# A wait for the cumulated gates set three slots later, and the products of one piece in another order

**Profile.** How to read it: one execution, slowest core, us unless ns; L and a number is a source line. 1 busy time by engine, 2 the same in 40 slices (tenths; PEclk the granted TensorE clock), 3 DMA queues, 4 the chain that set the end, 5 groups by cost and what they waited for, 6 DMA issues and landing times.

```text
span 567.2 us, 10336 instructions
## 1 busy us (share of the span) xinstructions
PE 548.2 (97%) x4136; PEld 401.6 (71%) x4136; DVE 254.0 (45%) x720; ACT 125.9 (22%) x325; POOL 84.1 (15%) x78
## 2 busy tenths in 40 slices
PE   7999799999989999999999999999999999999995
PEld 4889799998769999999886557545555454444441
DVE  3499967787567766663111145331111121222112
ACT  3102113436544222412000126011111111111101
POOL 0022901100122444450032000000000000000000
PEclk9999989999999999999999999999999999999999
DMA  9985514443043333445959908799999999999982
GB/s 273 317 303 201 186 69 150 150 149 116 34 150 103 119 123 122 147 167 195 411 214 411 422 18 298 309 424 418 419 422 420 419 420 420 420 421 420 419 360 79
DMA packets 41472, 150.85 MB, mean 266 GB/s; under 512 B 6300, under 2 KB 8908, under 8 KB 29004
## 3 DMA queue, kind: packets, MB, share of 16 engines
q1 hardware_dynamic: 40640, 149.51, 67.8%
q10 hardware_dynamic: 780, 0.62, 0.3%
HBM read 149.07 MB, written 1.05 MB: 265 GB/s over the span
## 4 chain that ended last, share of the span: by engine, by line
PE 85%; DMA 6%; DVE 4%; issue 2%; ACT 1%; SPq 0%; POOL 0%; DVEq 0%; POOLq 0%; ACTq 0%
PE piece L1773 11%; PE sum_ps L599 8%; PE score L599 7%; PE piece L1849 7%; PE piece L1826 7%; PE sum_ps L1773 7%; PE piece L1907 5%; DMA gates<-in_w_e_up_dram 5%; PE score L652 4%; PE piece L670 4%; PE outT_ps L652 4%; PE piece L1771 3%; PE value_ps L1773 2%; PE score L1654 2%; PE sum_ps L1771 1%
## 5 line engine op out<-in xcount | busy, mean ns | idle before, releaser
L629 DVE COPY work<-score 128x256 f32<-128x256 f32 x8 | 3.4, 425 | 59.7 <-PE score L622 59.7
L629 DVE COPY work<-sum_ps 128x256 f32<-128x256 f32 x8 | 3.4, 425 | 58.0 <-PE sum_ps L622 58.0
L1773 PE MATMUL piece<-mid,expert 128*128 128x128 f32 x240 | 28.9, 275 | 0.0
L1826 PE MATMUL piece<-mid,stream 128*128 128x256 f32 x128 | 28.4, 381 | 0.5 <-DVE mid L1115 0.5
L1773 PEld LDWEIGHTS piece<-mid,expert 128*128 128x128 f32 x240 | 27.9, 192 | 0.5 <-issue 0.5
L1849 PE MATMUL piece<-mid,stream 128*128 128x256 f32 x128 | 28.0, 379 | 0.0
L1826 PEld LDWEIGHTS piece<-mid,stream 128*128 128x128 f32 x128 | 24.1, 190 | 3.9 <-issue 0.7
L588 DVE COPY work<-stream 128x256 f32 x56 | 12.6, 289 | 31.4 <-issue 31.4
L1849 PEld LDWEIGHTS piece<-mid,stream 128*128 128x128 f32 x128 | 24.2, 190 | 3.3
L670 PE MATMUL piece<-work 64*128 64x512 f32 x52 | 25.8, 615 | 0.3 <-ACT work L661 0.3
L826 POOL TENSOR_TENSOR early<-work,mid 128x512 f32<-128x512 f32 x8 | 10.9, 1363 | 87.7 <-ACT mid L1011 87.7
(11 more groups left out here) (417 smaller groups left out, 1314.3 us busy)
## 6 DMA issues: line engine op xcount, KB each, us to landing
stream<-in_w_in_dram SPq DMA_DIRECT2D x10, 2048.0 KB, 8.0
early<-in_w_e_gate_dram SPq DMA_DIRECT2D x11, 1024.0 KB, 18.2
early<-in_w_e_down_dram SPq DMA_DIRECT2D x11, 1024.0 KB, 27.3
expert<-in_w_in_dram SPq DMA_DIRECT2D x5, 2048.0 KB, 7.9
mid<-in_w_e_gate_dram SPq DMA_DIRECT2D x9, 1024.0 KB, 14.6
stream<-in_w_e_down_dram SPq DMA_DIRECT2D x8, 1024.0 KB, 23.2
expert<-in_w_e_up_dram SPq DMA_DIRECT2D x7, 1024.0 KB, 13.9
early<-in_w_e_up_dram SPq DMA_DIRECT2D x7, 1024.0 KB, 26.0
```

The costliest lines, as they stand in the source:

```text
L1773: ins = pe.matmul(out, w_part[:, k, :], h_part[:, k, :], start=(k == 0), stop=(k == 3))
L1826: ins = pe.matmul(ps[:, SEQ * half:SEQ * half + SEQ], w[:, k, P * ch:P * ch + P], hT[:, k, :], start=(k == 0), stop=(k == KD - 1))
```

**Starting point.**

| what | before |
|---|---|
| time, median of three runs | 568.92 us |
| the profiled execution: time, span | 568.97 us, 567.2 us |
| TensorE (PE) busy in the span | 548.2 us (97%) |
| VectorE (DVE) busy | 254.0 us (45%) |
| ScalarE (ACT) busy | 125.9 us (22%) |
| GpSimd (POOL) busy | 84.1 us (15%) |
| mean granted TensorE clock | 0.992 |

**Task.**

```python
h = rmsnorm(x)                                   # 256 x 1024
aq, ak, av, ao, ai, af, bq, bk, bv, cq, ck, cv, gates = split(h @ w_in)
# A: mLSTM, 4 heads; lf = log_sigmoid(af + bias), b = cumsum(lf); dmat = b_t - b_s + ig_s
# B: chunked attention, 8 heads of 64: bq, bk = rmsnorm per head, softmax(q k^T + bias) v
# C: differential attention, 4 heads: two softmaxes subtracted, RMSNorm per head
y = sig(g0) * (ha @ w_br[0]) + sig(g1) * (hb @ w_br[1]) + sig(g2) * (hc @ w_br[2])
x = x + y @ w_o
x = x + hier_moe(rmsnorm(x))                     # top group, then top 2 of its 8 experts
```

**Change tried.** TensorE's wait for the copy of the cumulated gates moves from slot `IG + 3` = 9 to slot `U0` = 12. For a quartered piece that follows an unquartered norm piece, TensorE computes the first of the piece's own products, the head sums, and the second own product ahead of the shared products, and then waits for the exponential of those head sums; ScalarE makes logarithm and exponential ahead of its copy of the shared products.

```diff
 # ScalarE, slot i
-                    if i in quartered:
+                    heads_first = i - 1 in norm_pieces and i - 1 not in quartered
+                    if i in quartered and not heads_first:
                         q = quartered.index(i)
                         act.wait_ge(shared_done, q + 1)
...
                         act.activation(rs_w[j % 2], rs_w[j % 2], ACT.Exp, scale=-0.5).then_inc(rs_ready, 1)
+                    if i in quartered and heads_first:
+                        q = quartered.index(i)
+                        act.wait_ge(shared_done, q + 1)
+                        if q >= 2:
+                            act.wait_ge(z_ready, q - 1)
+                        act.copy(shared_of(i)[:, 0:3 * P], shared_bank(i)[:, 0:3 * P]).then_inc(shared_read, 1)
 # TensorE, head_sums(i)
                         if shared_bank(i) is sum_ps:
-                            pe.wait_ge(shared_read, sum(p <= i for p in quartered))
+                            pe.wait_ge(shared_read, sum(p < i or p == i and i - 1 in quartered for p in quartered))
                         pe.matmul(sum_ps[:, :], c("blocks"), sq[j % 2], start=True, stop=True).then_inc(ss_done, 1)
 # TensorE, slot i
-                    if i == IG + 3:
+                    if i == U0:
                         pe.wait_ge(ig_v_step, 8)
                     unit_steps(i)
...
+                            heads_first = i - 1 in norm_pieces and i - 1 not in quartered
+
+                            def own_products():
+
+                                pe.wait_ge(bank_free[i % 2], freed(i - 2))
+                                product(ps[:, 0:P], quarter(i, 0, 1), h[1][0])
+                                if heads_first:
+                                    head_sums(i)
+                                if i == IG - 1:
+                                    pe.wait_ge(bank_free[IG % 2], freed(IG - 2))
+                                    input_gates()
+                                product(ps[:, P * (2 - swap):P * (3 - swap)], quarter(i, 1, 1), h_sums[:, 3])
+
+                            if heads_first:
+                                own_products()
                             if shared_bank(i) is sum_ps:
-                                pe.wait_ge(rs_ready, sum(p <= i - 2 for p in norm_pieces))
+                                pe.wait_ge(rs_ready, sum(p <= i - 2 + heads_first for p in norm_pieces))
                             product(shared_ps[0], quarter(i, 0, 0), h[0][0])
...
                             product(shared_ps[2 - swap], quarter(i, 1, 0), h_sums[:, 2]).then_inc(shared_done, 1)
-                            pe.wait_ge(bank_free[i % 2], freed(i - 2))
-                            product(ps[:, 0:P], quarter(i, 0, 1), h[1][0])
-                            if i == IG - 1:
-                                pe.wait_ge(bank_free[IG % 2], freed(IG - 2))
-                                input_gates()
-                            product(ps[:, P * (2 - swap):P * (3 - swap)], quarter(i, 1, 1), h_sums[:, 3])
+                            if not heads_first:
+                                own_products()
...
                             product(ps[:, 3 * P:4 * P], s2, h_sums[:, 1])
-                            head_sums(i)
+                            if not heads_first:
+                                head_sums(i)
```

**Effect.** The edit saved 1.2% of the run time.

| what | after |
|---|---|
| time, median of four runs | 562.26 us (561.99 to 563.53) |
| the kernel before, runs beside it | 569.27 us (568.83 to 570.72) |
| ratio, 95% interval | 0.9877 (0.9853 to 0.9901) |
| the profiled execution: time, span | 562.31 us, 560.5 us |
| mean granted TensorE clock | 0.998 |

The kernel became 7.0 us faster. The forecast was 564.0 with a range of 562.6 to 565.4, so the median lay 0.3 us under the range. In the two profiled executions most of the gain, 4.9 us, lies where TensorE no longer waits for the copy of the cumulated gates, and 1.5 us more lie where its clock held behind the moved stop.

A forecast was written before the change was run, and what follows sets the result against it. The prediction took TensorE, with its standstills and its clock afterwards, to bound the kernel. From 568.9 us it took 5.0 for the first edit and about 0 for the second: 564.0 us, range 562.6 to 565.4.

The forecast's parts named there:

- What sets the pace: Around the change TensorE's back-to-back products set the time; its standstills and its clock afterwards count, so the first gain lasts.
- The wait for the cumulated gates: Slots 9 to 12: moving the wait gains 3.83 + 1.58 - 0.35, about 5.0 us.
- a new stop of 0.35 us: Piece 9: TensorE stops after its first product for the second weight sum, about 0.35 us, taken off the gain.
- TensorE's stop for the last keys of attention unit B: Slot 20: the 2.39 us wait becomes some 2.3 us inside piece 19, moving but staying as long.
- the slow matmuls after it move with it: about 0: Behind the stop moved from slot 20 to piece 19: slow matmuls follow it there too, so about 0 gained.
- the low end of the range: Piece 19: the clock holds through the moved wait, giving 562.6 us.
- The path to slower: Pieces 9 to 12 wait for VectorE's sums; piece 19's stop, some 4 us, adds to slot 20's: 572.9 us, chance 0.03.

The follow-up runs named there:

- the first edit: Kernel before with only TensorE's wait for the cumulated gates moved from slot 9 to slot 12: 563.41 us, ratio 0.9895.
- the second edit: Kernel after with the wait for the cumulated gates put back to slot 9, leaving only piece 19's new order: 567.66 us, ratio 0.9984.

**Why the prediction was right on the first edit and wrong on the clock behind the second stop.**

- **What sets the pace.** The prediction said that TensorE does, and that time saved by removing a stop there is not lost again later. Right: none of TensorE's later waits grew, and the wait for the last expert weights stayed at 1.3 us.
- **The wait for the cumulated gates: 5.0 us. Right, and the main cause of the gain.** TensorE used to stand still in slot 9 until VectorE had copied the cumulated gates, and now asks for that copy in slot 12, where it is long done. The forecast took 3.83 us of standing still and 1.58 us of slow matmuls behind it, less a new stop of 0.35 us for VectorE's second weight sum of piece 9. The new stop measured 0.28 us (the prediction's own rows give 0.29: 68.04 less 66.86 and a product of 0.89), the matmuls of piece 9 ran at full speed, and the stretch from the end of slot 8 to the start of piece 10 became 4.9 us shorter (12.03 to 7.10). That four weight-sum operations of VectorE stand ahead of the copy is so in the trace, though the rows cited show one of them. With that wait moved alone, the order of piece 19 as before, a profiled execution whose clock fell behind the second stop just as it did in the kernel before had a span 5.0 us shorter (562.2 against 567.2), and the median of six runs was 563.41 us against 569.15.
- **TensorE's stop for the last keys of attention unit B: moved, not shortened. Right.** The forecast had TensorE wait some 2.3 us inside piece 19, for ScalarE's exponential, instead of 2.39 us at slot 20, for the keys themselves. It waits 2.24 us; the exponential is late because ScalarE is in its softmax until 157.55; from the start of piece 19 to the scores of slot 20 it was 9.66 us and is 9.71.
- **The step that failed: "the slow matmuls after it move with it: about 0", and with it the low end of the range.** In the profiled execution the clock did not fall behind the moved stop, which gave another 1.5 us. The prediction named this case, as the low end, but put that end at 562.6 us, where its own terms give 568.9 - 5.0 - 1.6 = 562.3. And it took as one fixed outcome what differs from execution to execution. The unchanged kernel, run six more times, took 563.92 us (561.85 to 565.08), and in its profile the clock averaged 0.55 for 3.7 us behind the same 2.24 us stop, at a cost of 1.6 us; a second fall and a wait in its first 12 us cost 1.4 us more. The median of all ten runs is 563.5 us, inside the range: that the first four runs had their median below it was luck, as far as these ten show. The first edit alone spreads the same way, from 561.79 to 565.53.
- **So of the 7.0 us measured some 5.0 us come from the wait, and most of the rest goes with the clock.** Between the two profiled executions, whose spans differ by 6.7 us, it is 4.9 us from the wait, 1.5 from the clock behind the second stop and 0.3 from the first microseconds; for the runs without a profile this split is not shown. Nor was it shown that the second edit has any lasting worth: with it alone the time was 567.66 us against 569.15, ratio 0.9984 with an interval that reaches 1.0, and the ten runs with both edits have a median of 563.5 us against 563.41 with the first alone. Mean clocks of 0.997 or more, which in the profiles without the stop at slot 9 go with a clock that held behind the second stop, were seen in 8 of 16 runs with both edits (ten as they are, six with the stop reached 1.79 us later) and in 5 of 12 with the first alone (six and six); a lower mean does not say where the clock fell, and these counts do not tell the orders apart.
- **The path to slower** (VectorE's sums stopping TensorE in pieces 9 to 12, the new stop at piece 19 added to the old one at slot 20) did not come about: the sums stopped TensorE for 0.28 us, and at slot 20 no stop was left.

The Trainium skill, in "TensorE: Matmul & The Clock Gate", section "Part 1: The HAM clock gate", says of the slow matmuls at a kernel's start that their number is "run-variable" for the same kernel. Behind a stop inside the kernel the two profiles of the kernel after differ in the same way: none behind the 2.24 us stop in one, a stretch of 3.7 us at 0.55 in the other.

**What to carry to other kernels.**

Price a stop of TensorE as two terms: the time it stands still (2.24 us in both profiles of the kernel after), and the slow matmuls that may follow, which cost 1.6 us in one of them and nothing in the other; give the second a share of the runs, and let the range reach from none of it to all of it. When a wait moves from one place to another with the same length, expect nothing from it; to gain, put work into it: one more 0.89 us product in front of the moved stop cut it to 1.36 us, shortened the stretch around it from 9.71 to 8.82 us and brought the kernel to 561.64 us. A wait that only guards a buffer against later use, as TensorE's wait for the copy of the cumulated gates did, belongs at that use, not where it is first possible, above all where the engine that fulfils it has other work queued ahead.

**What the runs showed of the hardware.**

Three things were not expected. A stop of 2.24 us was followed by matmuls at full speed in one execution and by 3.7 us at a granted clock of 0.55 in another of the same kernel. The fall need not come with the end of the stop: in the kernel before it came 0.3 us ahead of the end of the stop at slot 9 (70.4 against 70.69) and 0.6 us behind that of the stop at slot 20 (169.4 against 168.79); behind the second stop it came 0.9 us later with the first edit alone, and 1.4 us later in the second profile of the kernel after. What decides in an execution whether the clock falls stays open. And one such fall, 1.6 us here, is 0.3% of the kernel's time: ten runs of one kernel spread over 3.2 us (561.85 to 565.08), with mean granted clocks of 0.997 to 1.000 in the four fastest and 0.992 in the two slowest.
